# Cache copies in 176 pieces, and the final norm's statistics two blocks later

## The edit

The copies are cut into pieces of 120, 252 or 255 rows, 176 in all (11 for each decode sequence). Six of them are issued in each pair from T = 1 on, after the Relu of blocks 0, 3, 15, 18, 28 and 31, on four semaphores in turn. In `SLOTS` the final norm's statistics ("E") go from slots 1 and 3 to slots 3 and 5, and the output, its store and the reload of x ("y", "ST", "LX") from slots 5 and 7 to slots 7 and 9.

```diff
+    D2D = [(g, b, i * nr, nr) for b in range(NSB) for g, n, nr in ((0, 1, 120), (1, 2, 252), (2, 8, 255)) for i in range(n)]
+    D2D_AT = {(1 + m // 6, (0, 3, 15, 18, 28, 31)[m % 6]): m for m in range(len(D2D))}
...
-        s_d2d = sem("d2d")
+        s_d2d = [sem("d2d%d" % i) for i in range(4)]
...
-        SLOTS = {1: [("sP", -1, 0), ("LC", 1), ("E", -1, 0)], 3: [("E", -1, 1)], 5: [("y", -1, 0), ("ST", -1, 0), ("LX", 1, 0), ("a", 1, 0)],
-                 7: [("y", -1, 1), ("ST", -1, 1), ("LX", 1, 1), ("b", 1, 0)], 9: [("a", 1, 1)], 11: [("b", 1, 1), ("LN", 2, 0)],
+        SLOTS = {1: [("sP", -1, 0), ("LC", 1)], 3: [("E", -1, 0)], 5: [("E", -1, 1), ("a", 1, 0)],
+                 7: [("y", -1, 0), ("ST", -1, 0), ("LX", 1, 0), ("b", 1, 0)],
+                 9: [("y", -1, 1), ("ST", -1, 1), ("LX", 1, 1), ("a", 1, 1)], 11: [("b", 1, 1), ("LN", 2, 0)],
...
-                    if T % 2 == 0 and T < 32 and i == 13:
-
-                        b = T // 2
-                        for g in range(3):
-                            e.dma_start(out=kvs[g][b, 0:WIN[g] - 8, :], in_=ck[g][b, 8:WIN[g], :]).then_inc(s_d2d, 16)
+                    if (T, i) in D2D_AT:
+
+                        m = D2D_AT[T, i]
+                        g, b, r0, nr = D2D[m]
+                        e.dma_start(out=kvs[g][b, r0:r0 + nr, :], in_=ck[g][b, r0 + 8:r0 + 8 + nr, :]).then_inc(s_d2d[m % 4], 16)
...
-            W.wait_ge(s_d2d, 16 * 48)
+            for m in range(4):
+                W.wait_ge(s_d2d[m], 16 * (len(D2D) // 4))
```

## The computation

```python
x = x + mix                       # attention groups and convolution through w_out
x = x + squared_relu_mlp(rmsnorm(x, norm_mlp_g[l]), w_up[l], w_down[l])
...
y = rmsnorm(x, norm_final_g)

def rmsnorm(x, g):
    xf = x.astype(jnp.float32)
    y = xf * lax.rsqrt(jnp.mean(xf * xf, axis=-1, keepdims=True) + EPS)
    return (y * g.astype(jnp.float32)).astype(x.dtype)

# decode: WINDOWS = (128, 512, 2048)
ctx = jnp.concatenate([kv_pasts[g], kv_new], axis=1)
new_kv.append(ctx[:, n_ctx - min(WINDOWS[g], n_ctx):])
```

## Baseline

| what | value |
|---|---|
| time, median of 3 runs | 3208.64 us (3207.32 to 3212.92) |
| time of the profiled execution | 3202.52 us |
| its span, slowest core (5) | 3201.0 us (cores 3171.4 to 3201.0) |
| TensorE matmul busy | 3035.2 us, 95% |
| VectorE / ScalarE busy | 1332.6 us, 42% / 1079.4 us, 34% |
| mean granted TensorE clock, core 5 | 0.985 |
| DMA queue of the copies (q10) | 87.30 MB, 9.6% of the 16 engines' span |
| TensorE line 740 waiting for ScalarE line 906, after 1400 us | 22.7 us in 28 waits, longest 1.6 us |

### Its profile

The page is one execution under the profiler, slowest core; times in us unless marked ns, Lnnn a source line. Parts: engine busy times, 40 slices in busy tenths (PEclk is TensorE's granted clock), DMA queues, the critical chain, the costliest instruction groups (busy, mean ns, idle before and its releaser), DMA issues.

```text
span 3201.0 us, 65617 instructions; the slowest of 8 cores (3171.4 to 3201.0 us)
## 1 busy us (share of the span) xinstructions
PE 3035.2 (95%) x23307; PEld 1950.0 (61%) x23307; DVE 1332.6 (42%) x2928; ACT 1079.4 (34%) x2400; POOL 198.0 (6%) x256
## 2 busy tenths in 40 slices
PE   5997999998996999999999999999999999998998
PEld 2664464664653666666666666666666666665665
DVE  5455548458344333343333433334333343333332
ACT  4244246356333223233232332323323233222332
POOL 2201101101001000000000000000000000000000
PEclk9998999999997999999999999999999999999999
DMA  8414436444146734526345263452634526324130
GB/s 167 69 55 107 111 76 163 85 94 125 38 154 206 182 76 105 120 65 150 76 105 121 64 151 72 109 120 64 152 68 113 120 63 153 77 84 107 39 116 21
DMA packets 169051, 331.62 MB, mean 104 GB/s; under 512 B 32448, under 2 KB 124640, under 8 KB 166624
## 3 DMA queue, kind: packets, MB, share of 16 engines
q1 hardware_dynamic: 94080, 172.92, 18.7%
q0 software_dynamic: 71312, 67.19, 13.8%
q10 hardware_dynamic: 3344, 87.30, 9.6%
HBM read 309.57 MB, written 176.39 MB: 152 GB/s over the span
## 4 chain that ended last, share of the span: by engine, by line
PE 84%; DMA 4%; ACT 3%; DVE 3%; issue 3%; SPq 1%; POOL 1%; ACTq 0%; DVEq 0%; POOLq 0%
PE pp L751 28%; PE pp L740 26%; PE pp L567 13%; PE pp L679 7%; PE pp L534 4%; ACT junkB L880 1%; PE pp L689 1%; PE pp L537 1%; DMA w_in_sb<-w_in 1%; SPq L1342 1%; PE pp L583 1%; DMA xtB<-xp 1%; PE pp L702 1%; PE pp L664 1%; PE pp L512 1%
## 5 line engine op out<-in xcount | busy, mean ns | idle before, releaser
L740 PE MATMUL pp<-xn1T,w_up_sb 128*128 128x256 bf16 (+1 forms) x8448 | 1072.2, 271 | 27.5 <-ACT hr L906 26.4
L751 PE MATMUL pp<-w_down_sb,h1T 128*128 128x512 bf16 x4160 | 1058.6, 379 | 7.3 <-DMA w_down_sb<-w_down_b 7.3
L740 PEld LDWEIGHTS pp<-xn1T,w_up_sb 128*128 128x128 bf16 x8448 | 804.7, 98 | 279.7 <-issue 38.1
L906 ACT ACTIVATE hr<-pp 128x256 bf16<-128x256 f32 (+1 forms) x1056 | 393.2, 380 | 1162.2 <-PE pp L740 1143.9
L1166 DVE TENSOR_TENSOR h1T<-hr 128x256 bf16<-128x256 bf16 (+1 forms) x1056 | 301.0, 289 | 1015.7 <-ACT hr L906 961.9
L751 PEld LDWEIGHTS pp<-w_down_sb,h1T 128*128 128x128 bf16 x4160 | 403.1, 98 | 289.4 <-issue 9.0
L567 PE MATMUL pp<-xnT,w_in_sb 128*128 128x512 bf16 x2304 | 538.2, 383 | 23.3 <-DMA w_in_sb<-w_in 10.4
L567 PEld LDWEIGHTS pp<-xnT,w_in_sb 128*128 128x128 bf16 x2304 | 212.9, 98 | 269.0 <-issue 37.6
L679 PE MATMUL pp<-w_out_sb,attnT 128*128 128x512 bf16 x1040 | 249.0, 383 | 18.7 <-DMA attnT<-cvT 10.0
L863 ACT ACTIVATE PT<-pp 128x1024 bf16<-128x1024 f32 x171 | 174.3, 1023 | 106.4 <-PE pp L587 104.0
L1033 DVE TENSOR_TENSOR PT<-PT,mask 128x1024 bf16<-128x1024 bf16 (+1 forms) x192 | 129.3, 674 | 185.7 <-ACT PT L863 170.6
(11 more groups left out here) (138 smaller groups left out, 2009.4 us busy)
## 6 DMA issues: line engine op xcount, KB each, us to landing
kvs<-ck ACTq DMA_DIRECT2D x16, 4080.0 KB, 29.4
xt<-xp SPq DMA_DIRECT2D x64, 512.0 KB, 4.8
xtB<-xp SPq DMA_DIRECT2D x64, 512.0 KB, 5.1
yp<-xtB SPq DMA_DIRECT2D x64, 512.0 KB, 3.7
NZ<-osb SPq DMA_DIRECT2D x192, 130.0 KB, 2.2
NZt<-NZ SPq DMA_DIRECT2D x64, 390.0 KB, 8.8
kvs<-ck ACTq DMA_DIRECT2D x16, 1008.0 KB, 16.5
sK<-ck POOLq DMA_DIRECT2D x52, 256.0 KB, 4.2
```

What stands on the lines that cost most here:

```text
L740: ins = e.matmul(bank(v % 2)[:, 0:N], lhsT=w_up_sb[:, i // 8, kc, (i % 8) * 128:(i % 8 + 1) * 128], rhs=xn1T[T % 2][:, kc, 0:N], start=kc ...
L751: ins = e.matmul(psD[s][:, half * 512:(half + 1) * 512], lhsT=h1T[v % NH][:, s * 128:(s + 1) * 128], rhs=w_down_sb[:, i, half * 512:(half ...
L906: e.activation(out=hr[v % NHR][:, 0:N], in_=bank(v % 2)[:, 0:N], func=AF.Relu).then_inc(s_hr, 1)
```

## Expected

TensorE was taken to bound the 31 full pairs after the first, busy 65.97 of 66.72 us. Removing the 0.75 us wait in 30 pairs, 22.5 us at most, with nothing from spreading copies, took 3208.6 to 3187 us; range 3181 to 3202.

## Measured

Faster: a run takes 1.5% less time than it did.

The kernel takes 3159.0 us (3158.3 to 3160.1, four runs) against 3208.0 us before (3201.9 to 3212.9, four runs): a ratio of 0.985 with a 95% interval of 0.983 to 0.987, 49 us less. The profiled execution spans 3158.5 us on its slowest core, against 3201.0 us; the cores lie between 3144.1 and 3158.5 us, against 3171.4 to 3201.0 us.

The account below looks back on a forecast made before the run.

Parts of the forecast that it names:

- The statistics leave the path, with a quarter of a microsecond to spare: Pair start: block 6's Relu ends about 2236.5, its up projection starts about 2236.75; statistics behind block 3's Relu cause no wait.
- The size of that wait, 0.75 us in 30 pairs, 22.5 us: Start of each full pair: TensorE waits 0.75 us for a Relu behind the statistics; removing it gains at most 22.5 us.
- the half-sized last pair, said to keep its wait: Last pair, half-sized: its wait at the start was to remain, so it was left out of the gain.
- Spreading the copies wins nothing on the path: Pairs with a copy take 66.72 us, those without 66.73 us, so spreading the copies gains nothing.
- The pieces cost nothing: ScalarE: 128 added issues of about 0.6 us, some 77 us in all, fall where it is idle two thirds of the time.
- Issues as long as 2.24 us as the way to slower: Issues of 2.24 us delay block 4's Relu about 1.4 us in 30 pairs: near 3228 us; slower by over 0.2%: 0.06.
- The later output, store and reload of x, said to keep some 6 us of margin: Later store and reload of the x rows still leave some 6 us before block 15 reads them.

## Looking back

### Why the prediction was right in direction and short by half

The main cause of the gain: at the start of each pair TensorE waited for a Relu that ScalarE could not do, because it was in the final norm's statistics; moved two blocks later, they hold up nothing. With the statistics moved alone, the time fell from 3200.1 to 3172.3 us, and TensorE's wait for the Relu in the steady pairs of core 5 from 23.9 us to 0.2 us. The second cause: the copies in bursts of 5.3 MB delayed loads on which TensorE then waited; with the copies in pieces alone the time fell by 13 us, from 3200.1 to 3186.8 us. Together the two gave 44 us beside the kernel before on one chip. The first timing's 49 us, against 22 us forecast, also had the kernel before at 3208.0 us, 6 to 8 us above what it took beside the experiments; neither cause is shown to explain that part.

- **The statistics leave the path, with a quarter of a microsecond to spare: right.** Behind the moved statistics, the Relu that is due next ends 0.37 us before the projection that needs its bank, with a copy's issue of 0.52 us ahead of the statistics in the same pair.
- **The size of that wait, 0.75 us in 30 pairs, 22.5 us: too small.** Undisturbed cores took 2087.0 us from the first pair's last addition to the last pair's, and 2057.0 us after: 30.0 us. Four things were left out. More time is lost than the idle time shows: the pair fell from 66.72 to 65.81 us, by 0.91, because the row of a group of matmuls ends about 0.16 us after the next group could have started (eight up matmuls show 1.03 us alone, and start 0.87 us apart in a row). The sum counts 30 pairs, where there are 31 full ones. In the last pairs, without decode attention, the gain is larger, from 65.2 or 65.3 to 64.0 us. And the half-sized last pair, said to keep its wait, lost it: 30.5 to 29.6 us, with 60.6 to 59.5 us for the pair ahead of it.
- **Spreading the copies wins nothing on the path: wrong, and the step that failed.** The forecast put this term at nothing; alone it measured 13 us. It was read from two neighbouring pairs of one core, 66.72 us with a burst and 66.73 us without. That shows that a typical burst costs nothing. It does not show the rare one: a pair reloads x into its buffer in two halves, the second is issued close ahead of the burst, and once, after a store of 9.1 us, 0.9 us behind it; it then landed after 26.6 us instead of about 5, and the pair took 11.3 us more. Four other cores had a pair, each with a burst in it, that was 1.6 to 1.9 us too long, with TensorE idle for nothing that the profile shows. In the first pair the burst ran into the load of the down projection's weights, whose slowest part took 60.8 us on one core: that pair took 84.0 us there against 73.8 us after. The metric takes the slowest of eight cores, so a rare wait on any of them counts. With the pieces alone all cores agreed within 0.2 us from the first pair's last addition to the last pair's, where they had differed by 11 us, and the first pair took 71.2 us in the mean of the cores instead of 76.1.
- **The pieces cost nothing: right.** Without any copies the kernel took 3157.1 us, against 3157.8 us with all 176 pieces; an issue took 0.52 us in the median.
- **Issues as long as 2.24 us as the way to slower: it did not come.** The longest of the 176 issues took 0.64 us. Before, every issue over 0.64 us was one of the burst's two larger copies (504 and 2040 rows).
- **The later output, store and reload of x, said to keep some 6 us of margin: harmless only because of the pieces.** In the kernel after, a reload landed at least 4.8 us before it was read. With the copies in bursts, and output, store and reload moved along with the statistics, the kernel took 3188.5 us, 16 us more than with the statistics moved alone, and one pair took 85.2 us. With pieces, the two places of the output agree: 3157.0 and 3157.8 us.

The Trainium skill says, in "DMA: Bandwidth & Descriptors", section "Issuing engines are not separate DMA queues", that transfers issued by the scalar, sync or gpsimd engine run on the same 16 DMA engines and interleave, whoever started them. The trace of the kernel before agrees: a reload on SyncE's queue took 26.6 us instead of about 5 when it was issued 0.9 us behind a burst on ScalarE's queue.

What stays open: the pieces are smaller, spread over the run and begin one pair later, all at once, and no run separates the three. The burst of the first pair was not moved by itself, so its share of the pieces' 13 us is known from the traces alone (5 us in the mean of the cores, 10 us on the slowest one). Why TensorE stood idle in the four long pairs is not shown; the end of an instruction packet 1.3 to 1.6 us before it went on is the only sign. Why the reload and the burst fall into step after a collision was not tried either.

### What to carry to other kernels

Put a reduction on the engine that frees the matmul's banks where other matmuls stand between the ones that need them, and price a removed wait by the change in the spacing of starts, not by the idle time in the row. A background copy that costs nothing in a typical pair can still set the time through one late load on one core: look at the longest landing of the loads that share the DMA engines and at every core, and issue the copy in pieces of the loads' size, spread out, after the loads that fill a pipeline.

### What the hardware showed that was not expected

- The moment of issue decides, not the mean share. In the three kernels with bursts, reloads of 512 KB issued up to 5 us ahead of a burst of 5.3 MB landed in 3.4 to 8.7 us. Eleven were issued up to 0.5 us behind its start, so ahead of its two large copies, and landed in 3.5 to 5.3 us; all nine that were issued 0.9 to 4.9 us behind took 19.0 to 32.5 us. Beside pieces of 0.5 MB the longest reload took 10.1 us.
- After the 8.27 us wait for the down projection's weights in the first pair, the four matmuls of a down projection took 1.86 us instead of 1.03, and the granted clock was 0.50 from 1083.5 to 1087.0 us: the lower of the two levels, 1.2 instead of 2.4 GHz. Behind the 8.70 us wait for the late reload it was 0.50 as well, from 2945 to 2950 us, and that pair took 11.3 us more. A wait for a load there cost more than its own length.
- With the statistics moved alone, one core's TensorE stood idle for 2.1 us with no wait shown; the granted clock was 0.54 in the 3 us from 1747 us on, and the pair took 3.9 us more.
